# Moving the positive part to ScalarE and one weight split ahead on GpSimd in a two-branch attention layer

## What was changed

For the first six stick-breaking heads ScalarE writes max(z, 0) into a third buffer, and VectorE's scan takes it as its second operand, so that VectorE's separate max-and-add goes away. Heads 6 and 7 and the halo rows keep the old form. On GpSimd exactly one pair's halo queries are copied after each split of key weights. On TensorE the first eighth of the next keys is no longer computed ahead between the halo scores and the values of head b; the whole half is computed at the start of the next stage.

```diff
+RELU_HEADS = H - 2
...
                     pool.tensor_tensor(lo, raw[RAW[i]], hi.bitcast(F32), ALU.subtract).then_inc(low_g, 1)
-                    if ORDER[w][0] == "k" and ORDER[w][1] < PAIRS:
+                    if ORDER[w][0] == "k":
                         halo_queries(ORDER[w][1] - 1)
-                    if ORDER[w] == ("k", PAIRS - 1):
-                        halo_queries(PAIRS - 1)
...
                 if p == 0:
                     pe.wait_ge(v_low, TB)
-                if p < 2:
-                    if p:
-                        pe.wait_ge(q_scaled, Q_AT[FX, 0] + 1)
-                    keys(p, 0, range(KT))
                 else:
-                    keys(p, 0, range(1, KT))
+                    pe.wait_ge(q_scaled, Q_AT[FX, p - 1] + 1)
+                keys(p, 0, range(KT))
...
                         score_halo(p - 1)
-                        pe.wait_ge(q_scaled, Q_AT[FX, p] + 1)
-                        keys(p + 1, 0, range(1))
                         values(b)
             score_halo(PAIRS - 1)
...
-            keys(PAIRS, 0, range(1, KT))
+            pe.wait_ge(q_scaled, 2 * PAIRS)
+            keys(PAIRS, 0, range(KT))
...
                 act.activation(prob(a)[rows, :], prob(a)[rows, :], ACT.Ln, bias=1.0).then_inc(lned, 1)
+                if a < RELU_HEADS:
+
+                    if a:
+                        act.wait_ge(scanned, a)
+                    else:
+                        act.wait_ge(f_dve, 2)
+                    act.activation(prob_buf[2], scores_of(a), ACT.Relu).then_inc(relued, 1)
...
                 dve.wait_ge(lned, a + 1)
+                if a < RELU_HEADS:
+                    dve.wait_ge(relued, a + 1)
+                    dve.tensor_tensor_scan(pr[:, ::-1], prob_buf[2][:, ::-1], pr[:, ::-1], 0.0, ALU.add, ALU.add).then_inc(scanned, 1)
+                    return
                 dve.scalar_tensor_tensor(out=pr, in0=s, scalar=0.0, in1=pr, op0=ALU.max, op1=ALU.add).then_inc(summed, 1)
-                dve.wait_ge(summed, a + 1)
+                dve.wait_ge(summed, a + 1 - RELU_HEADS)
```

More of the change, by code:

```diff
@@ L265, in build @@
         scored, halo_scored, score_free = sem("scored"), sem("halo_scored"), sem("score_free")
-        absd, expd, lned, summed, scanned, sb_w = (sem(n) for n in ("absd", "expd", "lned", "summed", "scanned", "sb_w"))
+        absd, expd, lned, relued, summed, scanned, sb_w = (sem(n) for n in (
+            "absd", "expd", "lned", "relued", "summed", "scanned", "sb_w"))
         fx_exp, inv_den, fx_w = sem("fx_exp"), sem("inv_den"), sem("fx_w")
```

## The computation

```python
# stick-breaking branch, 8 heads of width 64
z = q @ k.T * scale
strict = k_pos < q_pos
log_fail = where(strict, log_sigmoid(-z), 0.0)
after = cumsum(log_fail, axis=3, reverse=True) - log_fail
w = where(strict, exp(log_sigmoid(z) + after), 0.0)
out = w @ v
# then: 8 forgetting-attention heads (softmax), two sigmoid gates, branch and output
# projections, residual; RMSNorm, up-projection 1024 -> 2 x 2816, causal convolution of
# width 3, silu(gate) * value, down-projection, residual
```

## Where the time went without the edit

| what | value |
|---|---|
| median time | 471.19 us |
| profiled execution, its own time | 471.07 us |
| span of the profiled core 5 | 469.3 us (8 cores: 463.8 to 469.3) |
| busy: TensorE, VectorE, ScalarE, GpSimd | 97%, 60%, 51%, 6% |
| slice 13 of 40 (140.8 to 152.5 us) and slice 14: granted clock in tenths | 9 and 8 |
| ScalarE rounds the key weights of pair 4 (timeline) | from 140.52 us for 1.06 us |
| GpSimd copies the halo queries of pair 3, then splits these weights (chain) | 150.35 us; 150.67 to 152.98 us |
| first TensorE instruction on them (chain) | 153.11 us |
| up and down projections: one of 22 rounds on TensorE (chain) | 3.58 us up, 1.40 us down |

### Its profile

One profiled execution on the slowest core, in us unless ns is written; L12 is line 12 of the kernel. 1 busy time (PEld: TensorE's weight loads), 2 busy tenths in 40 slices (PEclk: granted clock), 3 DMA queues, 4 the chain that ended last, 5 costly groups with the idle time before them and its releaser, 6 DMA issues.

```text
span 469.3 us, 7664 instructions; the slowest of 8 cores (463.8 to 469.3 us)
## 1 busy us (share of the span) xinstructions
PE 455.5 (97%) x2998; PEld 402.8 (86%) x2998; DVE 282.0 (60%) x503; ACT 240.6 (51%) x410; POOL 26.7 (6%) x31
## 2 busy tenths in 40 slices
PE   5999999999998999999999999999999999999996
PEld 5788769887886888899988888898999999999994
DVE  1691415798988694834257584772422667666675
ACT  2890435579687586623163644556034445445453
POOL 0100000220201053000000000000000000000000
PEclk9799999999999899999999999999999999999999
DMA  7883002061101122113005162465899999999991
GB/s 228 253 245 119 2 0 91 0 228 45 60 31 46 45 90 80 57 46 135 1 36 186 48 178 91 148 219 172 272 304 327 307 315 323 305 328 328 306 306 46
DMA packets 21763, 74.45 MB, mean 159 GB/s; under 512 B 2352, under 2 KB 3776, under 8 KB 21728
## 3 DMA queue, kind: packets, MB, share of 16 engines
q1 hardware_dynamic: 19360, 68.91, 45.5%
q10 hardware_dynamic: 2368, 5.06, 3.2%
HBM read 73.40 MB, written 0.56 MB: 158 GB/s over the span
## 4 chain that ended last, share of the span: by engine, by line
PE 81%; DVE 7%; ACT 4%; DMA 3%; POOL 2%; issue 1%; SPq 0%; DVEq 0%; ACTq 0%; POOLq 0%
PE project L424 15%; PE scores L424 15%; PE turn_and_values L848 5%; PE project L461 4%; PE project L463 4%; PE project L462 4%; PE project L429 3%; PE project L430 3%; PE project L431 3%; PE turn_and_values L549 3%; PE scores L429 2%; PE scores L431 2%; PE scores L430 2%; PE scores L535 2%; DVE prob L1348 2%; DMA raw<-in_wall 2%
## 5 line engine op out<-in xcount | busy, mean ns | idle before, releaser
L461 PE MATMUL project<-x_split,ring_h 128*128 128x512 f32 x112 | 45.9, 410 | 2.9 <-POOL ring_l L406 2.9
L463 PE MATMUL project<-x_split,ring_l 128*128 128x512 f32 x112 | 44.0, 393 | 0.0
L462 PE MATMUL project<-x_split,ring_h 128*128 128x512 f32 x112 | 43.9, 392 | 0.0
L424 PEld LDWEIGHTS project<-own_x_scaled,raw 128*128 128x128 f32 x336 | 39.4, 190 | 2.9 <-DVE prob L1439 1.7
L424 PE MATMUL project<-own_x_scaled,raw 128*128 128x130 f32 x336 | 40.9, 276 | 0.0
L424 PEld LDWEIGHTS scores<-token_scale,raw 128*128 128x128 f32 x336 | 39.2, 190 | 0.7
L424 PE MATMUL scores<-token_scale,raw 128*128 128x130 f32 x336 | 39.7, 274 | 0.0
L1235 ACT ACTIVATE prob<-stage,cols 128x128 f32<-128x128 f32 x44 | 19.3, 486 | 29.3 <-DVE stage L1641 29.3
L429 PE MATMUL project<-ring_h,x_split 128*128 128x256 f32 (+1 forms) x112 | 33.3, 297 | 0.2 <-POOL ring_l L406 0.2
L431 PE MATMUL project<-ring_h,x_split 128*128 128x256 f32 (+1 forms) x112 | 32.9, 294 | 0.0
L430 PE MATMUL project<-ring_l,x_split 128*128 128x256 f32 (+1 forms) x112 | 32.9, 294 | 0.0
(11 more groups left out here) (253 smaller groups left out, 1034.4 us busy)
## 6 DMA issues: line engine op xcount, KB each, us to landing
raw<-in_wall SPq DMA_DIRECT2D x105, 512.0 KB, 6.2
attn_out<-in_wall SPq DMA_DIRECT2D x9, 512.0 KB, 6.3
raw<-in_xt SPq DMA_DIRECT2D x8, 512.0 KB, 5.0
cum<-in_wall SPq DMA_DIRECT2D x8, 512.0 KB, 6.1
raw<-neg_cum_forget ACTq DMA_DIRECT2D x4, 512.0 KB, 4.9
cum<-neg_cum_forget ACTq DMA_DIRECT2D x4, 512.0 KB, 5.4
prob<-in_xt ACTq DMA_DIRECT2D x1, 520.0 KB, 4.5
out<-attn_out ACTq DMA_DIRECT2D x1, 256.0 KB, 2.4
```

Of the source, the lines that this page charges most:

```text
L424: mm = pe.matmul(o[:, 0:T], raw[RAW[i]][:, kt * P:(kt + 1) * P], moving[:, kt, :], start=kt == first, stop=kt == last)
L461: pe.matmul(pjb[c], hi[:, kt, :], xh, start=kt == 0, stop=False)
L462: pe.matmul(pjb[c], hi[:, kt, :], xl, start=False, stop=False)
L463: mm = pe.matmul(pjb[c], lo[:, kt, :], xh, start=False, stop=kt == KT - 1)
```

## Expected

TensorE, almost always at work in the stick-breaking stages, was taken as the bound, so its waits count: 2.9 + 1.7 + 0.7 - 0.5 = 4.8 us gained, giving 466.4 us, range 464.0 to 469.4 us.

## Timing with the edit

New time over old: 0.9848, so faster.

The changed kernel took 463.01 us (median of four runs, 462.49 to 463.80) against 470.31 us for the kernel before, measured with it: a ratio of 0.9848, 95% interval 0.9812 to 0.9883. On another chip the same pair gave 464.82 against 470.65 us, a ratio of 0.9890 (0.9849 to 0.9930).

What follows compares the result with a forecast made beforehand.

Steps and rivals of the forecast that it cites:

- The wait, 2.9 us: TensorE's single wait near 150 us for GpSimd's remainder of pair 4's key weights goes: 2.9 us gained.
- The low clock behind it, 1.7 us: Behind that wait, granted clock 0.54 for 3 us and 0.89 for 3 more; most of the 1.7 us lost comes back.
- VectorE's relief, 0.7 us: In the stick-breaking stages the max-and-add leaves VectorE, so TensorE's 0.7 us of waits for its key remainders should go.
- 0.5 us for new waits of the values: Values of head b lose 0.7 us of key work covering their transposition; 0.5 us of new waits allowed against the gain.
- ScalarE's added passes, feared to delay the weights: Weights of head a or b late in three stages, low clock after each wait: about 474 us; slower by over 0.5%: 0.04.
- The gain is carried to the end: Up and down projections: TensorE sets the pace despite DMA queues 0.98 busy, so the stretch moves forward; some may be lost.

## Afterwards

### Why the prediction was wrong

It forecast a gain of 4.8 us, to 466.4 us with 464.0 as the lower bound. The time was 463.01 us, a gain of 7.3 us, below the range. Direction and mechanism were right, the size was not.

**The main cause is one wait of TensorE for GpSimd and the low clock behind it.** On every core of the kernel before TensorE stood still for 2.9 us near 150 us, until the remainder of the key weights of pair 4 was there. The stretch of 35 matmuls around it took 11.8 us, and takes 7.2 us in the changed kernel: 4.6 of the 6.0 us that the changed kernel gains on each core. Either order alone removes it. With GpSimd's early split alone the stretch took 7.1 us, with the keys moved behind the values on TensorE alone 7.4 us, and each alone gained 3 us (ratios 0.9937 and 0.9931). Taking the early split out of the full change cost nothing that the time shows (464.43 us, against 464.82 for the full change on the same chip). The prediction rested on the early split and gave TensorE's order half a sentence; either would have done.

**Step by step.**

- *The wait, 2.9 us: right.* With only the positive part moved to ScalarE the wait stayed, and two cores kept the full clock behind it: there the 35 matmuls took 10.2 us, without the wait 7.2. That is 3.0 us.
- *The low clock behind it, 1.7 us: right.* In the same run five cores fell to 1.2 GHz, half the full clock, for 3.4 us and took 11.5 to 11.9 us for these matmuls, those that didn't 10.2: 1.5 us. In no profiled run without the wait did the clock fall there. TensorE had stood still for 2.9 us just before it fell. The Trainium skill ("TensorE: Matmul & The Clock Gate", Part 1) has the clock set by how busy TensorE has been recently; the clock fell on 14 of the 16 cores with the wait, as that would have it, and on two it didn't.
- *VectorE's relief, 0.7 us: this term was mis-sized.* With nothing but the positive part moved to ScalarE, the 200th to the 735th matmul, which hold TensorE's two waits for VectorE's key remainders, took 1.6 us less (97.8 against 99.4). The 0.7 us was read from the list of waits, which counts from the modelled end of the matmul before (0.40 us after its start), while matmuls of this kind start every 0.23 us. From start to start the two waits cost 0.60 and 0.48 us; with the slower matmul behind each that is 1.2 of the 1.6 us, and the rest isn't traced to a wait.
- *0.5 us for new waits of the values: too much.* These are waits for VectorE's share of the transposed weights, once the key matmuls that covered it are moved. With TensorE's order alone they come (0.9 us in two pieces, and the 200th to the 735th matmul take 0.7 us more); with VectorE relieved they don't. In the full change this stretch is 1.4 us shorter than before (98.0 against 99.4), 0.2 us less than with the relief alone. Further on, where the last stick-breaking pair ends, TensorE waits 0.4 us anew for ScalarE.
- *ScalarE's added passes, feared to delay the weights: they don't.* They take 1.01 us each, and TensorE's list of waits has none for the weights of these heads.
- *The gain is carried to the end: right.* From the 900th to the 2900th matmul both kernels take the same within 0.5 us (268.5 and 269.0), although the DMA queues are 0.98 busy in the projections. What was gained before is still there at the 2900th matmul.

The 4.6 us at the wait and the 1.4 us before it make 6.0 us on each core (399.5 to 393.5 us from the 200th to the 2900th matmul; further on 0.4 us is gained and 0.5 us lost), not 4.8. The other 1.3 us of the 7.3 was luck as far as the record shows: on a second chip the same pair gave 470.65 and 464.82 us, a gain of 5.8. The metric picks the slowest core, and by the traces which one that is depends mostly on the first 200 matmuls, 43 to 49 us by core and run, and on the wait at the end. In the four runs behind the 463.01 us, 4 of 32 cores had a mean clock of 0.996 or less, and the slowest core ended 1.8 us behind the median core on average; in the six later runs of the same kernel it was 15 of 48 cores and 3.3 us. So the point forecast was off by the undersized relief and a needless allowance, and the range was a little too narrow for the rest: a gain of 6.0 us would have been inside it.

From 148 to 172 us the chain of the kernel after runs through VectorE, for the last pair and the halo rows, which keep the old form. TensorE's list has only one wait there, of 0.4 us, so what it would bring to move these passes too isn't shown. The chain of core 1 (start, us, line):

```profile
147.96 1.24 DVE prob L1353
149.22 2.30 DVE prob L1355
151.55 1.22 DVE prob L1361
```

### What to carry to other kernels

Where an in-order engine serves two consumers, look for work that is ready and stands behind a wait of the other: here key weights rounded by 141.6 us lay until 150.7 us because of the wait before copying one more pair's queries first. Such a wait can be taken away at either end, by producing sooner or by asking later, and doing both pays once. Price a short wait of TensorE from start to start of its matmuls against their usual distance, not from the list of waits, and price the time at the lower clock behind it as a term of its own.

### What the runs showed of the hardware

Behind the same pause of 2.9 us the clock fell on all eight cores of the kernel before, and on six of eight with only the positive part moved, for 3.4 us on most and 6.8 us on one core in each. Such a fall also comes where the change does nothing, at 11 us of the run: on two cores of the kernel before, and in the other profiled runs on none to three. There too TensorE has stood still just before, waiting for the first rounded weights. Waits of core 5, where the clock fell for 6.8 us, and of core 1, where it didn't, kernel before:

```profile
PE project L624 <- ACT ring_h L900: 4.6, 1, 4.6
```
```profile
PE project L624 <- ACT ring_h L900: 2.3, 1, 2.3
```

The length of the pause doesn't decide it alone: on core 3 the clock fell behind 2.3 us as well, and cores 7 and 4 kept the full clock behind 3.0 and 3.4 us. Windows 0 to 30 us of cores 5 and 1:

```profile
0.00:30.00 30.00, 24.36 (x107) 20.51 (x108) 15.67 (x16) 19.59 (x25) 2.02 (x8) 0.89 0.81 236
```
```profile
0.00:30.00 30.00, 26.68 (x124) 22.12 (x125) 16.27 (x17) 20.29 (x25) 1.47 (x8) 1.00 0.81 239
```

Core 5, the first, had done 107 matmuls by 30 us and core 1 124, and core 5 was the slowest at the end.

The scan on VectorE takes 2.29 us, but 3.15 to 3.19 us on each of the eight cores where GpSimd subtracts all along beside it. Timeline of the kernel after, slowest core:

```profile
155.79 6.76 POOL L408 TENSOR_TENSOR ring_l<-raw,ring_h 128x1024 fp32r<-128x1024 f32 x2 [9.68 <-ACT ring_h L896]
...
155.92 1.22 DVE L1353 SCALAR_TENSOR_TENSOR prob<-scores,prob 128x1024 f32<-128x1024 f32 x1
...
157.17 3.18 DVE L1355 TENSOR_TENSOR_SCAN prob<-prob 128x1024 f32<-128x1024 f32 x1
...
160.38 1.22 DVE L1361 TENSOR_TENSOR prob<-scores,prob 128x1024 f32<-128x1024 f32 x1
```

GpSimd is slowed as well, as far as its rough spans tell: of the two splits in the line the first took 2.41 us and the second, from 158.2 us beside most of the scan, 4.39 us; such a split alone takes 2.4 us. The two VectorE passes that read one operand from the scores keep their 1.22 us. The Trainium skill ("GPSIMD Engine Reference", Key points) says that GpSimd shares its SBUF interfaces with VectorE and contends with instructions that have two SBUF inputs; the trace agrees, as the scan is the one of the three whose operands all lie in SBUF.
